# The scan's last column is copied into the state by GpSimd instead of VectorE

### Which function is being tuned?

```
xc = conv_b + sum_k conv_w[k] * shifted(x_branch)         # width 4, causal
r, i = sigmoid(xc @ gate_a + b), sigmoid(xc @ gate_x + b)  # per head of 128
a = exp(-8 * r * softplus(-lam))
b = sqrt(1 - a*a) * (i * xc)
h[t] = a[t] * h[t-1] + b[t]                                # over all 2048 positions
x = x + (h * silu(g)) @ w_out
```

### Which lines change?

The copy of the last column leaves VectorE's stream, together with VectorE's wait for its own scan. GpSimd gets the same copy and signals the same semaphore. It stands in front of the y product of the same tile, behind the wait for the scan that the y product has already, and ahead of the y product's other waits.

```diff
@@ pool_program
         def y_product(m):
             w.wait_ge(s_h, m + 1)
+            if m < ALONE:
+                e.tensor_copy(out=hstate[:, m % NCB:m % NCB + 1],
+                              in_=thi_buf(m)[:, 511:512]).then_inc(s_hs, 1)
             w.wait_ge(s_tgb, m + 1)
             if m < NCB:
@@ dve_program, scans
                 e.tensor_tensor_scan(out=thi_buf(m)[:, :], data0=at_buf(m)[:, :], data1=thi_buf(m)[:, :],
                                      initial=hstate[:, m % NCB:m % NCB + 1], op0=ALU.mult,
                                      op1=ALU.add).then_inc(s_h, 1)
-                if m < ALONE:
-                    w.wait_ge(s_h, m + 1)
-                    e.tensor_copy(out=hstate[:, m % NCB:m % NCB + 1],
-                                  in_=thi_buf(m)[:, 511:512]).then_inc(s_hs, 1)
```

### What did one profiled run look like?

One profiled execution on the slowest core, in us unless ns is written; L12 is line 12 of the kernel. 1 busy time (PEld: TensorE's weight loads), 2 busy tenths in 40 slices (PEclk: granted clock), 3 DMA queues, 4 the chain that ended last, 5 costly groups with the idle time before them and its releaser, 6 DMA issues.

```text
span 865.7 us, 14880 instructions; the slowest of 8 cores (855.6 to 865.7 us)
## 1 busy us (share of the span) xinstructions
PE 774.5 (89%) x4645; PEld 456.5 (53%) x4716; DVE 577.3 (67%) x893; ACT 479.0 (55%) x743; POOL 360.7 (42%) x321
## 2 busy tenths in 40 slices
PE   2799999898999999999998999999998989896882
PEld 2344468543444477656443477466543468762452
DVE  1366562367688784656698775456789775568977
ACT  5223350555767764545865773645766664367852
POOL 4004441104565544113675645103565645025672
PEclk9899999999999999999999999999999999999997
DMA  9997999999696699888879599998979883600004
GB/s 177 176 159 122 203 171 204 185 162 169 107 206 93 98 176 195 171 147 120 120 145 219 89 167 181 171 162 110 152 109 204 138 177 52 96 1 0 1 25 171
DMA packets 103021, 119.79 MB, mean 138 GB/s; under 512 B 2464, under 2 KB 97568, under 8 KB 102944
## 3 DMA queue, kind: packets, MB, share of 16 engines
q0 software_dynamic: 78816, 79.43, 66.0%
q1 hardware_dynamic: 24128, 39.40, 15.1%
HBM read 183.57 MB, written 14.68 MB: 229 GB/s over the span
## 4 chain that ended last, share of the span: by engine, by line
PE 46%; DVE 20%; DMA 10%; issue 10%; ACT 8%; POOL 3%; DVEq 1%; ACTq 0%; POOLq 0%; SPq 0%
PE ps L901 12%; PE ps L868 8%; PE ps L948 7%; PE ps L879 6%; DMA stg<-a_pk 4%; PE ps L918 4%; PE ps L926 4%; DVE XC L1441 4%; DVE THI L1494 4%; DMA vw<-a_pk 3%; DVE GU L1399 3%; PE ps L853 2%; DMA x<-xa 2%; DVE TH L1395 2%; DVE xa L1308 2%
## 5 line engine op out<-in xcount | busy, mean ns | idle before, releaser
L879 PE MATMUL ps<-hTA,stg 128*128 128x512 bf16 x1002 | 232.1, 382 | 10.6 <-DVE TH L1395 7.1
L879 PEld LDWEIGHTS ps<-hTA,stg 128*128 128x128 bf16 x1024 | 98.7, 98 | 127.0 <-issue 18.0
L774 POOL TENSOR_TENSOR vn<-TH,GU 128x512 bf16<-128x512 f32 x64 | 86.4, 1350 | 131.1 <-DVE TH L1406 131.1
L1441 DVE SCALAR_TENSOR_TENSOR XC<-ps,par_sb,XC 128x511 f32<-128x511 f32 x144 | 107.7, 748 | 15.9 <-DVE XC L1433 0.5
L901 PE MATMUL ps<-stg,vn 128*128 128x256 bf16 x1024 | 114.7, 273 | 2.8 <-DMA stg<-a_pk 1.6
L901 PEld LDWEIGHTS ps<-stg,vn 128*128 128x128 bf16 x1024 | 100.0, 98 | 16.2 <-issue 3.5
L918 PE MATMUL ps<-hTB,winB 128*128 128x512 bf16 x365 | 88.3, 381 | 9.4 <-DVE XC L1441 6.5
L926 PE MATMUL ps<-hTB,winB 128*128 128x512 bf16 x376 | 89.4, 385 | 2.3 <-DVE TG L1468 1.7
L684 POOL DMA_DIRECT2D stg<-a_pk x56 | 52.1, 932 | 78.7 <-PE ps L901 31.5
L789 POOL TENSOR_TENSOR AQ<-AT 128x512 f32<-128x512 f32 x42 | 48.4, 1167 | 73.0 <-ACT AT L1108 73.0
L1395 DVE SCALAR_TENSOR_TENSOR TH<-TH,ps 128x512 f32<-128x512 f32 x64 | 43.7, 683 | 46.8 <-ACT TH L1140 46.8
(11 more groups left out here) (126 smaller groups left out, 1179.0 us busy)
## 6 DMA issues: line engine op xcount, KB each, us to landing
stg<-a_pk POOLq DMA_DIRECT2D x56, 1024.0 KB, 13.8
xa<-x SPq DMA_DIRECT2D x40, 512.0 KB, 9.3
stg<-b_out POOLq DMA_DIRECT2D x12, 768.0 KB, 10.6
x<-xa SPq DMA_DIRECT2D x12, 512.0 KB, 10.3
winB<-b_in POOLq DMA_DIRECT2D x4, 1536.0 KB, 37.4
out<-xa SPq DMA_DIRECT2D x12, 512.0 KB, 7.3
vw<-a_pk POOLq DMA_DIRECT2D x4, 1024.0 KB, 23.3
rt<-x SPq DMA_DIRECT2D x4, 512.0 KB, 9.4
```

The lines of the kernel that those rows point to most:

```text
L774: e.tensor_tensor(out=vn[:, :, cc * 128:(cc + 1) * 128], in0=TH[cc % 2][:, :].rearrange("p (j t) -> p j t", j=4), in1=GU[cc % 2][:, :].rea ...
L879: ins = e.matmul(b[:, :], lhsT=wt[:, h, dk, n0:n0 + 128], rhs=hTA[:, dk, :], start=(dk == 0), stop=(dk == 7))
L1441: ins = e.scalar_tensor_tensor(out=xc_buf(m)[:, sh:512], in0=x_bank(m)[:, 0:512 - sh], scalar=par[:, P_CW + t * 12 + c:P_CW + t * 12 + c + 1],
```

### What were the times without the change?

| what | value |
|---|---|
| median of 3 runs | 873.62 us |
| the three runs | 870.09, 873.62 and 877.39 us |
| time of the profiled execution | 867.4 us |
| its span on the slowest core (core 2) | 865.7 us |
| spans of the eight cores | 855.6 to 865.7 us |
| TensorE matmul busy | 774.5 us, 89% |
| VectorE busy | 577.3 us, 67% |
| ScalarE busy | 479.0 us, 55% |
| GpSimd busy | 360.7 us, 42% |

### Did it help?

The kernel now needs 0.51% less time.

| | median | runs |
|---|---|---|
| before | 873.25 us | 22 |
| after | 868.03 us | 22 |

The ratio of after to before is 0.9949, with a 95% interval of 0.9934 to 0.9964: 4.5 us less, between 3.1 and 5.8. A few runs on each side, in which a die ran at a lower clock, are left out of the ratio. The forecast was 2.4 us less and 871.2 us.

A forecast was written before the change was run, and what follows sets the result against it. VectorE's bursts behind scans were taken to stop TensorE in the U/G parts. 4.4 us saved on VectorE minus 2.0 added on GpSimd made 2.4 less: 873.62 to 871.2 us, range 866.0 to 877.0.

The forecast's parts named there:

- VectorE's burst: In the parts with U and G products, VectorE runs almost without gap from scans to TensorE's stops; shortening this ends stops sooner.
- my rival with the clock staying up: At 468 us a shorter TensorE stop keeps the clock up and weight loads don't matter: 4.7 us less, 868.9 us; chance 0.12.
- VectorE's part, 4.4 us: Saving at TensorE's stops behind scan pairs: four TH stops 2.3 us, two XC stops 1.2, three more XC stops 0.9.
- the pair ahead of the U/G part: Two scans before each part with U and G products: counted at nothing, as TensorE is full beside them.
- the covered pair at 626 us: Two scans whose first copy lies under a GpSimd product, so removing the copies saves only one, 0.29 us.
- a pair in the open: Two scans not held up by GpSimd: 2.98 us with copies, 2.40 without, so 0.58 us saved.
- the rival with the wait: On VectorE the next operation waits for the scan to empty anyway; saving shrinks to 1.5 us, 874.1 us; chance 0.05.
- GpSimd's part, 2.0 us: Cost of the copies added on GpSimd: ten on the path at 0.20 us each, with ends of 1.0 and 5.6 us.
- five y pairs: GpSimd's y products at 249, 273, 416, 471 and 671 us put ten copies on the path; the other 26 have slack.
- Counted at nothing: Scan pairs in output parts and ahead of U/G parts: no gain under a full TensorE; at most 5.2 us without that cover.
- The slower case: GpSimd's copies let waiting VectorE operations go first, 0.20 + 0.68 us each: net 4.4 us more, 878.0 us; chance 0.12.
- Hidden anyway: TensorE's stops pass to ScalarE's chain of tanh, table load, exponentials and roots, so nothing is gained: 873.6 us; chance 0.16.

The follow-up runs named there:

- kernel without copies: Changed kernel with GpSimd's copies and the waits for them removed, so state isn't carried: ratio 0.9919 to the kernel before.
- the one with both: Kernel before the change with a GpSimd copy into a spare column added, VectorE's copy and wait staying: ratio 1.0028 to the kernel before.
- kernel with the wait kept: Changed kernel, but VectorE still waits for its own scan before going on: ratio 1.0024 to the kernel before the change.
- the memset: Changed kernel with GpSimd's copy replaced by a memset of the same column to zero, state not carried: ratio 0.9928 to the kernel before.
- late copies: Kernel before the change with VectorE's copies moved one slot later, behind its next U and G work, none on GpSimd: ratio 0.9937 to the kernel before.

### Why was the prediction right, and where it was not?

**The sign and the mechanism.** Right. VectorE's burst ends TensorE's stops in the U/G parts, and both sides of the sum showed by themselves: VectorE's alone in the kernel without copies, GpSimd's alone in the one with both. The time, 868.03 us, lies in the range, which the runs' own scatter had made wide. The change measured 4.5 and 2.9 us against my 2.4. Between TensorE's rows the changed kernel gains 1.81 us in sweep two, 0.7 to 1.0 in sweep three where the clock holds, and 1.37 in sweep four, and it loses 0.34 in the last block: 3.5 to 3.8 us in all, which lies in both intervals. That 4.5 is near the 4.7 of my rival with the clock staying up is chance, for the clock didn't stay up.

**VectorE's part, 4.4 us.** Too small. Without any copy it is 2.28, 1.36 and 2.09 us in the three sweeps, from matmul to matmul, 5.7 together; my terms were 1.7, 1.2 and 1.5. Three steps were off. First, I counted the pair ahead of the U/G part at nothing. In sweep two TensorE has a stop of 0.33 us behind it at 219 us, and some 0.3 us more ahead of that at matmuls for layer A. Without copies it comes to the same matmul 215.69 - 200.57 = 15.12 us behind the first scan, where it was 219.32 - 203.56 = 15.76, and on six of the eight cores without a stop (core 2 before, the scan is the row at 203.56 above; core 4 of the kernel without copies):

```profile
219.32 1.89 PE L918 MATMUL ps<-hTB,winB 128*128 128x512 bf16 x8 [0.33 <-DVE XC L1441]
...
200.57 2.44 DVE L1491 TENSOR_TENSOR_SCAN THI<-AT,hstate,THI 128x512 f32<-128x512 f32 x2
...
215.69 1.89 PE L918 MATMUL ps<-hTB,winB 128*128 128x512 bf16 x8
```

So this pair gave 0.6 us. In sweeps three and four the one ahead gave nothing, as I had it. Second, the covered pair at 626 us gave more than one copy: its XC stop went from 1.29 us to 0.63 without copies, and to 0.76 in the changed kernel, where I took 0.29. The one at 427 gave nothing at its XC stop (1.27 before, 1.27 without copies, 1.39 after), but 0.30 us at a matmul for U and G soon behind the pair. Third, a pair in the open gave 0.61 us on VectorE (2.98 to 2.37), and 0.64 to 0.71 at TensorE's stops, not 0.58. Against these, 0.28 us went to the XCB stop of sweep two even without any copy on GpSimd.

**What of a copy is the wait.** I took 0.10 us as the copy and 0.19 as the wait. The kernel with the wait kept has 0.03 and 0.27. The sum was right, its parts weren't: I read the 0.10 from the start of the copy to the start of the next scan, but behind a wait alone the next operation comes 1.46 us behind the scan's start (half of 2.92), later than the copy's 1.38, so most of the 0.10 would pass in any case. It changed no number of the forecast but that of the rival with the wait, and it is what makes leaving the copies on VectorE as good.

**GpSimd's part, 2.0 us.** The sum is close, its terms less so, and that they meet is partly luck. A copy that isn't held up took 0.17 us where I had 0.20 between 0.10 and 0.56, and what counts is the 0.14 to the next start. In sweeps two and four the copies cost 0.49 and 0.72 us (0.77 and 0.80 when added to the kernel before), in sweep three 0.4 to 0.7: 1.6 to 1.9 us in all. I had placed it behind five y pairs at 0.40 us each. The time from each pair of scans to the next, changed kernel against no copy, shows 0.25 to 0.28 us behind four of them, nothing behind the one at 273 us, and 0.12 to 0.34 us behind four others that I had said had slack (near 209, 440, 640 and 697 us in the changed kernel).

**Counted at nothing.** The output parts: right, the time from the first to the second of their pairs is 15.58 us in sweep two in every kernel. In sweep four it is 15.41 before and 15.17 after, but only since the scan moved against TensorE, as said above. The clock behind the long stop: rightly left out of the sum; the stop went to 2.13 us and the clock still fell on 12 of the 16 cores profiled, against 4 of 8 before, so the larger gain didn't come. Not foreseen: parts of the gain end at loads, as in core 0, and behind sweep four the last stretch got longer, from 113.31 to 113.80 us (from its last pair to the last scan; 113.32 with both copies, 113.81 with the memset). 0.22 us of that is again the scan that moved. 0.34 us is TensorE's: on seven of the eight cores it needs 14.70 us instead of 14.37 from a matmul of the output product (L948) to one for XCB (L936) in the last block, at 747 to 762 us on core 0 before. What holds it there isn't traced.

**The rivals.** The slower case, 0.44 us or more a copy through handed-over reads, has part of its mechanism right and its cost wrong. 11 of the 36 copies are over the 0.44 us that I had named as a sign of being wrong. Five wait for scans (1.02 us) in the output parts, where it costs nothing; six take 0.64 us in the U/G parts, behind a VectorE operation that the y product would have had to wait for as well. The y pair at 248 us, in which one of them lies, stretched by 0.28 us and not by 0.9, and the cost in the kernel without copies, 0.49 us in sweep two, refutes the price. The wait that goes on by itself: refuted, 2.37 against 2.92 us. Hidden anyway: refuted as a whole, for the shorter bursts bring 5.7 us; only at the XCB stop of sweep two do 0.28 us pass to ScalarE.

### What carries over to other kernels?

A wait of an engine for its own last operation can cost more than the small operation behind it: here 0.27 us against 0.03. Before such an operation is given to another engine, try to put it a few operations later on its own; and where it goes to the other engine, one instruction for two tiles and a place behind what others wait for win back some of its cost there: in sweep two 0.40 and 0.15 us of 0.49, both together all of it. To see effects of 0.1%, time a stretch between two instructions that all cores repeat alike, and not the whole run; and take both from the engine that bounds the kernel, since a scan that is off that path shifted by 0.35 us here without any time being won.

### What did the runs show of the hardware?

A VectorE copy of 128x1 float32 took at most 0.154 us beside GpSimd's products (late copies, slowest core), one of 128x2 up to 1.22 us at the same places. The Trainium skill (SBUF — State Buffer, Who interferes with whom) says that a VectorE copy contends with GpSimd when it runs in a mode with two ports. These two rows fit that if two columns run in such a mode and one doesn't, which nothing here shows by itself.

A GpSimd copy of 128x1 float32 took 0.17 us alone, 0.64 or 1.02 us when it met a VectorE operation with two SBUF operands; a memset of the same column took 0.09 to 0.12 us at the same places. Behind one and the same stop of about 2.1 us the granted clock fell on some cores of a profile and held on others.
